# Expert weights in transfers of 4 MB and 2 MB, with rows of 32 KB and 16 KB a partition

## What was changed

The eight gate and up blocks of a task come in two transfers of 4 MB, the four down slots in two of 2 MB. A partition now reads rows that are contiguous in memory: four rows of the weight matrix together, 32 KB for gate and up (before 8 KB) and 16 KB for down (before two rows of 4 KB). So partition p holds rows 4p to 4p+3 of a unit instead of rows p, p+128 and so on, and the contraction blocks follow: `gather` and the transpose of the activation take every fourth channel, with a step of 16 bytes. SyncE waits until the last slot of a unit is free, and TensorE waits for a whole unit, on the semaphore of its first slot.

```diff
--- before.py
+++ after.py
@@ -55,6 +55,8 @@
 MIXER_USES = 2 * W_IN_GROUPS + 2 + 2 + 4
 TASK_USES = 12
 FREED = TASK_USES - 2
+UNITS = [(0, 4), (4, 4), (8, 2), (10, 2)]
+BODY_STARTS = [(MIXER_USES + TASK_USES * j + first) % NSLOT for j in range(TPB) for first, _ in UNITS]
 MASKED = -1e30
 
 F32 = mybir.dt.float32
@@ -357,12 +359,25 @@
         w_in_k = w_in.rearrange("(k p) n -> p k n", p=P)
         proj = {"yc": w_conv_o.rearrange("(k p) n -> p k n", p=P), "ya": w_attn_o.rearrange("(k p) n -> p k n", p=P),
                 "x": w_out.rearrange("(k p) n -> p k n", p=P)}
-        gu_k = w_gate_up.rearrange("e (k p) n -> e p k n", p=P)
-        dn_k = w_down.rearrange("e (k p) n -> e p k n", p=P)
+        gu_rows = UNITS[0][1]
+        gu_k = w_gate_up.rearrange("e (i p j) n -> e i p (j n)", p=P, j=gu_rows)
+        dn_k = w_down.rearrange("e (q p j) n -> e q p (j n)", p=P, j=4)
 
         def in_slot(u, k):
 
             return ring[:, u % NSLOT, :].rearrange("p (k n) -> p k n", k=k)
+
+        def unit_in_ring(first, width):
+
+            s = first % NSLOT
+            return ring[:, s:s + width, :].rearrange("p s n -> p (s n)")
+
+        def loads_before(j, first):
+
+            s = (MIXER_USES + TASK_USES * j + first) % NSLOT
+            done = sum(u % NSLOT == s for u in range(MIXER_USES))
+            in_body = BODY_STARTS[:len(UNITS) * j + [f for f, _ in UNITS].index(first)]
+            return s, done + in_body.count(s), BODY_STARTS.count(s)
 
         def mixer_source(u):
 
@@ -420,14 +435,11 @@
 
             def stream_task(e, it, j):
 
-                for i in range(TASK_USES):
-                    u = MIXER_USES + TASK_USES * j + i
-                    wait_for_slot(it, j, i)
-                    if i < 8:
-                        sp.dma_start(ring[:, u % NSLOT, :], gu_k[e, :, i, :]).then_inc(slot_loaded[u % NSLOT], 16)
-                    else:
-                        sp.dma_start(in_slot(u, 2), dn_k[e, :, 2 * (i - 8):2 * (i - 8) + 2, :])\
-                          .then_inc(slot_loaded[u % NSLOT], 16)
+                for first, width in UNITS:
+                    u = MIXER_USES + TASK_USES * j + first
+                    wait_for_slot(it, j, first + width - 1)
+                    source = gu_k[e, first // gu_rows] if first < 8 else dn_k[e, (first - 8) // 2]
+                    sp.dma_start(unit_in_ring(u, width), source).then_inc(slot_loaded[u % NSLOT], 16)
 
             for j in range(TPB):
                 stream_task(j, 0, j)
@@ -1224,9 +1236,10 @@
 
                 pe.wait_ge(pick_ready, pair + 1)
                 for k in range(4):
-                    c = P * (4 * half + k)
+                    i, j = divmod(4 * half + k, gu_rows)
                     for t in range(NT):
-                        ins = pe.matmul(bank[:, P * k:P * k + P], h_tok[:, t, c:c + P], pick[:, t, :],
+                        rows = h_tok[:, t, :].rearrange("p (i c j) -> p i j c", c=P, j=gu_rows)[:, i, j, :]
+                        ins = pe.matmul(bank[:, P * k:P * k + P], rows, pick[:, t, :],
                                         start=(t == 0), stop=(t == NT - 1))
                 ins.then_inc(gathered, 1)
 
@@ -1249,8 +1262,9 @@
                     if b == 0 and k % 4 == 0:
                         pe.wait_ge(xsT_ready, pair * 2 + (k // 4 + 1))
                     u = MIXER_USES + TASK_USES * j + k
-
-                    pe.wait_ge(slot_loaded[u % NSLOT], it * (16 * TPB * TASK_USES // NSLOT) + 16 * (u // NSLOT + 1))
+                    if k % gu_rows == 0:
+                        s, earlier, each_body = loads_before(j, k)
+                        pe.wait_ge(slot_loaded[s], it * (16 * each_body) + 16 * (earlier + 1))
                     for g in range(4):
                         bank, lo = ps[4 + g // 2], 64 * (g % 2)
                         ins = pe.matmul(bank[lo:lo + 64, :], xsT[parity][:, k, stationary],
@@ -1265,8 +1279,9 @@
             def down(it, j):
                 for k in range(KD):
                     u = MIXER_USES + TASK_USES * j + 8 + k // 2
-                    if k % 2 == 0:
-                        pe.wait_ge(slot_loaded[u % NSLOT], it * (16 * TPB * TASK_USES // NSLOT) + 16 * (u // NSLOT + 1))
+                    if k % 4 == 0:
+                        s, earlier, each_body = loads_before(j, 8 + k // 2)
+                        pe.wait_ge(slot_loaded[s], it * (16 * each_body) + 16 * (earlier + 1))
                     lo = P * (k % 4) + 64 * (k // 4)
                     w = in_slot(u, 2)[:, k % 2, :]
                     for half in range(2):
@@ -1291,7 +1306,8 @@
                         stay_warm(ps[7], KEEP_WARM)
                     pe.wait_ge(act_ready, task + 1)
                     for c in range(4):
-                        ins = pe.transpose(ps[7][:, P * c:P * c + P], act_sb[:, P * c:P * c + P], ident[:, :])
+                        column = act_sb[:, :].rearrange("p (c j) -> p j c", j=4)[:, c, :]
+                        ins = pe.transpose(ps[7][:, P * c:P * c + P], column, ident[:, :])
                     ins.then_inc(act_turned, 1)
                     pe.wait_ge(actT_ready, task + 1)
                     down(it, j)
```

## The program it belongs to

```python
def moe_ffn(h, w_router, b_router, w_gate_up, b_gate_up, w_down, b_down):  # h (256, 1024)
    logits = (h @ w_router + b_router).astype(jnp.float32)
    top_val, top_idx = lax.top_k(logits, TOP_K)  # 4 of 32 experts
    gates = jax.nn.softmax(top_val, axis=-1)
...
    def expert_block(args):
        xb, e = args
        gu = xb @ w_gate_up[e] + b_gate_up[e]  # (1024, 2048)
        x_glu, x_lin = jnp.split(gu, 2, axis=-1)
        x_glu = jnp.minimum(x_glu, SWIGLU_LIMIT)
        x_lin = jnp.clip(x_lin, -SWIGLU_LIMIT, SWIGLU_LIMIT)
        act = (x_glu * jax.nn.sigmoid(SWIGLU_ALPHA * x_glu)) * (x_lin + 1.0)
        return act @ w_down[e] + b_down[e]  # (1024, 1024)
...
def reference(x, ...):
    h = rmsnorm(x, g_mix)
    u = h @ w_in
...  # gated short convolution and forgetting attention
    x = x + mixed @ w_out
    h2 = rmsnorm(x, g_ffn).reshape(Bsz * S, D)
    x = x + moe_ffn(h2, w_router, b_router, w_gate_up, b_gate_up, w_down, b_down).reshape(Bsz, S, D)
    return rmsnorm(x, g_final)
```

## Baseline

| | |
|---|---|
| median of 3 runs | 1174.44 us (1174.0 to 1176.78) |
| span of the profiled execution | 1178.2 us |
| TensorE busy | 1121.2 us, 95% |
| VectorE, ScalarE busy | 268.1 us, 199.5 us |
| queue of the weight transfers, share of 16 DMA engines | 434.72 MB, 91.6% |
| gate and up transfers | 256 of 1024 KB, 20.6 us from issue to landing |
| down transfers | 128 of 1024 KB, 24.8 us from issue to landing |

### One profiled run, no edit

One profiled execution on the slowest core, in us unless ns is written; L12 is line 12 of the kernel. 1 busy time (PEld: TensorE's weight loads), 2 busy tenths in 40 slices (PEclk: granted clock), 3 DMA queues, 4 the chain that ended last, 5 costly groups with the idle time before them and its releaser, 6 DMA issues.

```text
span 1178.2 us, 14705 instructions
## 1 busy us (share of the span) xinstructions
PE 1121.2 (95%) x5784; PEld 546.1 (46%) x5784; DVE 268.1 (23%) x560; ACT 199.5 (17%) x382; POOL 48.2 (4%) x74
## 2 busy tenths in 40 slices
PE   8999999999999999999999989999999898999896
PEld 7988998533333334343333333333343333333332
DVE  4367457411111112121111121111120111111112
ACT  5455555200000001010000000000000000000002
POOL 2043003100000000000000000000000000000000
PEclk9899999899999999999999979999999999999998
DMA  9972455399999999999999999999999999999994
GB/s 328 387 269 97 173 184 179 115 382 418 417 417 417 418 417 417 418 418 417 417 418 418 417 416 417 417 417 417 418 418 418 418 417 418 418 418 418 418 418 189
DMA packets 87395, 436.77 MB, mean 371 GB/s; under 512 B 8288, under 2 KB 8288, under 8 KB 54560
## 3 DMA queue, kind: packets, MB, share of 16 engines
q1 hardware_dynamic: 86896, 434.72, 91.6%
q0 software_dynamic: 464, 1.58, 0.4%
HBM read 435.22 MB, written 1.05 MB: 370 GB/s over the span
## 4 chain that ended last, share of the span: by engine, by line
PE 58%; SPq 28%; DMA 5%; DVE 4%; issue 3%; ACT 2%; POOL 0%; DVEq 0%; ACTq 0%
PE ps L1256 21%; SPq L429 14%; SPq L427 13%; PE ps L1273 11%; PE ps L1081 10%; DMA ring<-in_w_gate_up 4%; PE ps L1242 3%; PE ps L1262 2%; PE ps L1073 2%; PE ps L1229 2%; ACT act_T L721 1%; PE ps L1294 1%; PE ps L1176 1%; PE ps L1091 1%; DVE act_sb L978 1%
## 5 line engine op out<-in xcount | busy, mean ns | idle before, releaser
L1256 PE MATMUL ps<-ring,xsT 128*64 128x512 f32 x2048 | 460.3, 597 | 13.2 <-DMA ring<-in_w_gate_up 10.6
L1256 PEld LDWEIGHTS ps<-ring,xsT 128*64 128x64 f32 x2048 | 144.4, 137 | 308.4 <-issue 264.7
L1273 PE MATMUL ps<-ring,act_T 128*64 128x512 f32 x1024 | 226.8, 595 | 22.2 <-ACT act_T L721 22.2
L1273 PEld LDWEIGHTS ps<-ring,act_T 128*64 128x64 f32 x1024 | 71.3, 137 | 157.2 <-issue 135.2
L972 DVE TENSOR_SCALAR glu<-ps 128x512 f32<-128x512 f32 x32 | 22.1, 692 | 477.5 <-PE ps L1256 477.5
L718 ACT ACTIVATE sig<-glu 128x512 f32<-128x512 f32 x32 | 20.2, 630 | 535.8 <-DVE glu L972 535.8
L1081 PE MATMUL ps<-hT,w_high 128*128 128x256 f32 x576 | 108.3, 290 | 0.4 <-DVEq L816 0.4
L771 DVE TENSOR_TENSOR w_low<-ring,w_high 128x512 fp32r<-128x512 f32 x111 | 78.5, 712 | 67.6 <-ACT w_high L593 67.2
L1081 PEld LDWEIGHTS ps<-hT,w_high 128*128 128x128 f32 x576 | 91.6, 196 | 2.3 <-issue 1.1
L981 DVE COPY ys<-ps 64x512 f32<-64x512 f32 x32 | 22.2, 694 | 308.5 <-PE ps L1273 308.5
L1081 PE MATMUL ps<-hT,w_low 128*128 128x256 f32 x288 | 82.4, 286 | 0.0
(11 more groups left out here) (233 smaller groups left out, 612.1 us busy)
## 6 DMA issues: line engine op xcount, KB each, us to landing
ring<-in_w_gate_up SPq DMA_DIRECT2D x256, 1024.0 KB, 20.6
ring<-in_w_down SPq DMA_DIRECT2D x128, 1024.0 KB, 24.8
ring<-in_w_in SPq DMA_DIRECT2D x20, 1024.0 KB, 14.3
ring<-in_w_out SPq DMA_DIRECT2D x4, 1024.0 KB, 4.8
ring<-in_w_conv_o SPq DMA_DIRECT2D x2, 1024.0 KB, 13.9
ring<-in_w_attn_o SPq DMA_DIRECT2D x2, 1024.0 KB, 9.0
x_res<-in_x SPq DMA_DIRECT2D x2, 512.0 KB, 3.8
out<-h_tok SPq DMA_DIRECT2D x4, 256.0 KB, 2.1
```

Of the source, the lines that this page charges most:

```text
L1256: ins = pe.matmul(bank[lo:lo + 64, :], xsT[parity][:, k, stationary], ring[:, u % NSLOT, 512 * g:512 * g + 512], start=(k == 0), stop=(k = ...
L1273: ins = pe.matmul(ps[7][64 * half:64 * half + 64, :], act_T[:, lo:lo + 64], w[:, 512 * half:512 * half + 512], start=(k == 0), stop=(k == ...
```

## Measured

The kernel now needs 3.3% more time.

| | before | after |
|---|---|---|
| median | 1174.96 us (1174.0 to 1176.78, 4 runs) | 1214.53 us (1211.44 to 1216.36, 4 runs) |
| ratio | | 1.0329, 95% interval 1.0307 to 1.0351 |
| span of the profiled execution | 1178.2 us | 1209.7 us |
| TensorE busy | 1121.2 us, 95% | 1168.5 us, 97% |

The change makes the kernel slower by 3.3%. From the page before: the shares by engine of the chain of waits that ended last, and the gather's matmuls (busy us, mean ns | idle before).

The account below looks back on a forecast made before the run. Transfers and TensorE nearly balance; transfers would end near 1178.2 - 36 + 10 = 1152 us, TensorE, which rules, at 1178.2 - 16 = 1162. Gain 16 us, less perhaps 2, from the 1174.4 median: 1160 us, range 1150 to 1181.

Parts of the forecast that it names:

- the strided reads of the gather and the transposes I take as free: In the gather and the activation's transposes: reading channels with a step was given no cost in the forecast.
- The 16 us that transfers had cost the second half: Last sixteen tasks: 470.4 us against 16 x 28.4 on TensorE, so transfers hold the end back by 16 us.
- a rival that would act like a small loss: In the gather: a slower strided weight load would act like the 1180 us rival; slower overall was given 0.17.
- That TensorE's own time sets the limit once transfers are faster: At the kernel's end: transfers finish near 1152 us in the profile, TensorE at 1162, and the later one rules.
- The rate of longer rows: Expert weight transfers: 32 KB and 16 KB rows give 437 and 432 GB/s; thirty tasks save 36 us of transfer.
- The price of large units: First reload and last unit cost 5 us each; rival without rate gain: 1174.4 + 6 = 1180 us, slower overall 0.17.
- Later restart: At the first reload: it waits for four contraction blocks instead of one, 7.0 us for 1.8, costing 5 us.
- longer last unit: At the end: four blocks instead of one follow the last gate and up landing, 7.0 us for 1.96, costing 5 us.

## Afterwards

### Why the prediction was wrong

The prediction was 1160 us with a range of 1150 to 1181 and 0.76 for faster; the measured median was 1214.53 us against 1174.96. The main cause is the gather's stationary operand, the one that TensorE loads as weights: the new contraction order reads it with a step of 16 bytes, and a task's gather took 3.93 us for 1.98. With the gather alone read in adjacent channels the changed kernel took 1158.72 us. With the strided gather alone, and nothing else changed, the kernel before rose from 1178.38 to 1214.04 us. (Both runs pair channels with the wrong weight rows, with the same instructions and transfers.)

**The step that failed: "the strided reads of the gather and the transposes I take as free".** The gather's instructions before and after, by weight load and matmul (ns least/median/most):

```profile
L1229 PEld LDWEIGHTS ps<-pick,h_tok x544: 186/192/192, 224.1 to 1155.0; 128*128 128x128 f32 x182
L1229 PE MATMUL ps<-pick,h_tok x544: 275/275/377, 224.2 to 1155.1; 128*128 128x128 f32 x182
```

```profile
L1242 PEld LDWEIGHTS ps<-pick,h_tok x544: 307/329/332, 219.1 to 1189.4; 128*128 128x128 f32 x182
L1242 PE MATMUL ps<-pick,h_tok x544: 397/397/500, 219.1 to 1189.5; 128*128 128x128 f32 x182
```

The weight load's median goes from 192 to 329 ns, 137 more, and a task's gather, sixteen such records (eight float32 matmuls) in a row, from 1.98 to 3.93 us, 124 to 246 ns a record, 122 more: a record's time follows its load. Over the first pair of tasks, 60.1 us for 56.7, it is +2.0 us in the task whose gather stands on TensorE's chain anyway, and +1.4 us in the one where it had been hidden behind the activation. That is 28.3 to 30.0 us a task, and sixteen pairs give 54 us. The 16 us that transfers had cost the second half are gone, which leaves 38 us. The medians differ by 39.6 us, and the runs at a mean granted clock of 0.993 or 0.994 by some 38 (1211.44 against 1173.27 and 1173.97).

The transposes of the activation read with the same step and cost almost nothing. Their weight loads rose from a median of 141 to 208 ns, but the four transposes went from 0.45 to 0.48 us a task where they follow other work, and, in the kernel with the gather alone set back to adjacent channels, from 0.67 to 0.76 where they start from a wait. So the step is free, or nearly so, in one of the two places. Why the same step adds 67 ns to a load there and 137 in the gather stays open; a transpose is one record in the trace, a gather matmul two.

The profile before had a hint. The gather spends 124 ns a record, with loads of 192 ns that overlap; the gate and up matmuls spend about 220 ns a record with loads of 137 ns hidden behind them. There is room for a slower load in the second kind (no run tried one) and none in the first. The prediction named a slower load only as a rival that would act like a small loss, about 1180 us, and gave it no price. A gather of twice the length, an estimate from the same row, adds 2 us a task where it stands on the chain, 32 to 64 us in all; less the 16 us of waits for transfers that is 16 to 48 us of loss.

**That TensorE's own time sets the limit once transfers are faster: right.** The forecast was that the 16 us go which transfers cost the second half. With the gather in adjacent channels the second half took 1143.62 - 688.33 = 455.3 us, 15.1 less, and no wait for a transfer was left. The median was 1158.72 us for the 1160 forecast, but against the kernel before beside it that is 19.7 us of gain, where the forecast had 14.4; at a mean granted clock of 0.994 it is 1156.18 against 1173.27 and 1173.97, some 17. The same balance sets what the stride costs: before, TensorE needed 28.4 us a task beside 30.1 us of transfers; with both the stride and the longer rows it is 30.0 beside 29.2.

**The rate of longer rows: right in direction, a little high in size.** Forecast were 437 and 432 GB/s for the two kinds of rows, 28.9 us a task. Large transfers with the old rows moved at 418 GB/s, large transfers with long rows at 431 as a mean over 860 us, which is 29.2 us for 12.58 MB. The Trainium skill, DMA: Bandwidth & Descriptors, section Where 436 GB/s comes from, puts a ceiling of 435.2 GB/s on the sixteen ports into SBUF. The 437 lay above it, and the 431 measured agrees with it.

**The price of large units: right in size.** Later restart and longer last unit were forecast at 1180 us if the rows brought no rate. With large transfers, the old rows and contiguous reads the kernel took 1184.91 us against 1178.38, 6.5 us more (ratio 1.0058, interval 1.0038 to 1.0078), for a forecast of 6. At the end 7.11 us of matmuls follow the last landing instead of 1.96. In that trace the first sixteen tasks took 9.1 us more and the last sixteen 0.6; how the 9.1 us divide between the later restart and the whole units that TensorE waits for was not separated.

Laid side by side, by medians: larger transfers alone +6.5 us, longer rows on top of them -26.2 us (1184.91 to 1158.72, with the transposes' step in it), the strided gather on top of both +55.8 us (1158.72 to 1214.53, in runs of different times). How the weight load reads SBUF was not tried beyond the three steps of 4, 8 and 16 bytes. Nor was a kernel tried that writes the channels in the new order, so that the gather would read adjacent ones and still pair them rightly; that it would keep the 1158.7 us is only argued.

### What to carry to other kernels

When a new layout in memory changes the contraction order, price every operand that follows it, and first those that TensorE loads as weights in a run of short matmuls: in this gather a step of 16 bytes in float32 doubled the time, while four transposes with the same step hardly changed. Where transfers and an engine are within some per cent of each other, a gain on one is capped by the other, and a loss on either counts in full once the waits for the other are used up: here 54 us more on TensorE, which had waited 16 us for transfers, cost 38. Split such a change into rows, size and order, since here they were worth -26, +6.5 and +56 us.

### What the runs showed of the hardware

- A weight load of 128 float32 columns from SBUF: back-to-back gather records at 124 ns each with a step of 4 bytes (1.98 us for sixteen), 130 ns with 8 (2.08 us), 246 ns with 16 (3.93 us). The Trainium skill, SBUF — State Buffer, section Door 1: The DMA port swizzle, tells of lines of 16 bytes, of which at least two hits each are needed for full speed. The step of 16 bytes (one value a line) agrees with it, that of 8 bytes (two) within 5%; its count of four float32 values as a free step does not fit the gather, and the measurement decides.
- The same step of 16 bytes in the transposes of the activation: load 141 to 208 ns, four in a row 0.45 to 0.48 us.
- Weight transfers whose rows a partition are 32 KB and 16 KB moved at 431 GB/s, with 8 KB and 4 KB at 418 GB/s, at the same 4 MB and 2 MB a transfer.
- A transfer's size alone, 4 MB for 1 MB with the same rows, left the rate over 260 to 1120 us at 418 GB/s.
